# Two attention passes of a mixing layer put into one software pipeline

### Which function is being tuned?

```python
# neighbourhood_attention (x): local scores with a bias, then the context's, one softmax
s_loc = jnp.where(col_valid[:, None, :], s_loc + bias, NEG_INF)
s_ctx = jnp.einsum('brqhd,bkhd->bhrqk', q, kc) * scale
scores = jnp.concatenate([s_loc.reshape(b, h, rows, GRID_W, n_loc), s_ctx], axis=-1)
p = jax.nn.softmax(scores, axis=-1)

def context_attention(q, k, v):
    sc = jnp.einsum('bqhd,bkhd->bhqk', q, k) * dh ** -0.5
    return jnp.einsum('bhqk,bkhd->bqhd', jax.nn.softmax(sc, axis=-1), v).reshape(b, l, h * dh)

def token_mix(hx, hc, ..., with_ctx_out):
    na_x = neighbourhood_attention(qx, kx, vx, kc_h, vc_h, rpb, rows)
    out_x = jnp.concatenate([na_x, pool_x], axis=-1) @ w_out
    if with_ctx_out:
        na_c = context_attention(qc, kc_h, vc_h)
        out_c = jnp.concatenate([na_c, pool_c], axis=-1) @ w_out
```

### What does the change do?

The second call and the border before it are gone: the first mixing layer now makes one call with 8 pairs, of which the first four are heads of x and the last four heads of ctx. `attention` takes the number of keys, and whether there is a bias, as functions of the step. The last mixing layer (`last`) still makes one call with four pairs, and the call of the later latent attention passes constants.

```diff
-            def attention(pairs, keys, biased, bias, scores, ...):
+            def attention(pairs, span, biased, bias, scores, ...):
...
-                blocks = keys // P
+                keys = lambda u: span(u // 2, u % 2)
+                added = [u for u in range(U) if biased(u // 2, u % 2)]
...
-                    return banks[:, 2 * (u % 2):2 * (u % 2) + 2, 0:keys]
+                    return banks[:, 2 * (u % 2):2 * (u % 2) + 2, 0:keys(u)]
...
-                            if biased:
+                            if t in added:
...
-                attention(NA_HEADS // 2, TT, T, lambda pair, q: bias[:, q, 2 * pair:2 * pair + 2, :],
-                          ...
-                if not last:
-                    if not pool:
-                        border(but=S.pool)
-                    attention(NA_HEADS // 2, T, 0, None,
-                          ...
+                heads = NA_HEADS // 2
+
+                def tokens(pair):
+                    return (0, T) if pair < heads else (T, TT)
+
+                def na_scores(pair, m, q):
+                    first, p = tokens(pair)[0] + q * P, pair % heads
+                    return [(qk[head_rows(m), p, first:first + P], qk[head_rows(m), 4 + p, tokens(pair)[0]:TT])]
+
+                def na_values(pair, m, kb):
+                    h = 2 * (pair % heads) + m
+                    return v_na[:, tokens(pair)[0] // P + kb, h * HEAD_DIM:(h + 1) * HEAD_DIM]
+
+                attention(heads if last else 2 * heads, lambda pair, q: TT - tokens(pair)[0], lambda pair, q: T - tokens(pair)[0],
+                          lambda pair, q: bias[:, q, 2 * pair:2 * pair + 2, :], na_scores, na_values, prob, probT, na_out,
+                          lambda pair, buf: buf[:, pair % heads, slice(*tokens(pair))])
```

More of the change, by code:

```diff
@@ L964, in ffn, with attention @@
                 post_norm(layer, 4 * f + 1, 6 * f + 2, n, 0.5)
-            def attention(pairs, keys, biased, bias, scores, values, p_buf, pt_buf, out_at, finish):
+            def attention(pairs, span, biased, bias, scores, values, p_buf, pt_buf, out_at, finish):
                 U = 2 * pairs
@@ L973, in attention, with turned_bank @@
                 b_hi, b_lo = S.o_hi_done.n, S.o_lo_done.n
-                blocks = keys // P
+                keys = lambda u: span(u // 2, u % 2)
+                added = [u for u in range(U) if biased(u // 2, u % 2)]
                 side_by_side = out_at(0, 0)[0].start != out_at(0, 1)[0].start
                 def score(u):
-                    return banks[:, 2 * (u % 2):2 * (u % 2) + 2, 0:keys]
-                def turned_bank():
-                    return banks[:, 4:6, 0:keys]
+                    return banks[:, 2 * (u % 2):2 * (u % 2) + 2, 0:keys(u)]
+                def turned_bank(u):
+                    return banks[:, 4:6, 0:keys(u)]
                 def put_scores(u):
@@ L1005, in attention @@
                             for m in range(2):
-                                for kb in range(blocks):
-                                    mm = e.transpose(turned_bank()[:, m, kb * P:kb * P + P], p_buf[:, u % 2, m, kb * P:kb * P + P], eye[:, :])
+                                for kb in range(keys(u) // P):
+                                    mm = e.transpose(turned_bank(u)[:, m, kb * P:kb * P + P], p_buf[:, u % 2, m, kb * P:kb * P + P], eye[:, :])
                             mm.then_inc(S.flipped.sem, 1)
@@ L1014, in attention @@
                                 e.wait_ge(S.o_lo_done.sem, b_lo + pair - 1)
+                            blocks = keys(u) // P
                             order = [(kb, m) for kb in range(blocks) for m in range(2)] if side_by_side else [(kb, m) for m in range(2) for kb in range(blocks)]
@@ L1024, in attention @@
                             e.wait_ge(S.scored.sem, b_sc + t + 1)
-                            if biased:
-                                local = score(t)[:, :, 0:biased]
+                            if t in added:
+                                local = score(t)[:, :, 0:biased(t // 2, t % 2)]
                                 e.tensor_tensor(local, local, bias(t // 2, t % 2), ALU.add).then_inc(S.biased.sem, 1)
-                                e.wait_ge(S.biased.sem, b_bi + t + 1)
+                                e.wait_ge(S.biased.sem, b_bi + added.index(t) + 1)
                             e.tensor_reduce(stat[:, c:c + 2], score(t), AX.X, ALU.max, negate=True).then_inc(S.topped.sem, 1)
@@ L1036, in attention @@
                             for m in range(2):
-                                pr = p_buf[:, u % 2, m, 0:keys]
+                                pr = p_buf[:, u % 2, m, 0:keys(u)]
                                 mm = e.tensor_scalar(pr, pr, stat[:, 18 + c + m:19 + c + m], None, ALU.mult)
@@ L1052, in attention @@
                             for m in range(2):
-                                mm = e.activation(p_buf[:, t % 2, m, 0:keys], score(t)[:, m, :], ACT.Exp, bias=stat[:, 10 + c + m:11 + c + m],
+                                mm = e.activation(p_buf[:, t % 2, m, 0:keys(t)], score(t)[:, m, :], ACT.Exp, bias=stat[:, 10 + c + m:11 + c + m],
                                                   accum_out=stat[:, 14 + c + m:15 + c + m])
@@ L1064, in attention @@
                                 e.wait_ge(S.mixed.sem, b_mix + u - 1)
-                            e.activation(pt_buf[:, u % 2, :, 0:keys], turned_bank(), ACT.Copy).then_inc(S.turned.sem, 1)
+                            e.activation(pt_buf[:, u % 2, :, 0:keys(u)], turned_bank(u), ACT.Copy).then_inc(S.turned.sem, 1)
                 for of in (S.scored, S.topped, S.exped, S.inverted, S.normed, S.flipped, S.turned, S.mixed):
                     of.n += U
-                if biased:
-                    S.biased.n += U
+                S.biased.n += len(added)
                 S.o_hi_done.n += pairs
@@ L1318, in na_out @@
                     return head_rows(m), q * P
-                def na_values(first):
-                    return lambda pair, m, kb: v_na[:, first + kb, (2 * pair + m) * HEAD_DIM:(2 * pair + m + 1) * HEAD_DIM]
-                attention(NA_HEADS // 2, TT, T, lambda pair, q: bias[:, q, 2 * pair:2 * pair + 2, :],
-                          lambda pair, m, q: [(qk[head_rows(m), pair, q * P:q * P + P], qk[head_rows(m), 4 + pair, :])],
-                          na_values(0), prob, probT, na_out, lambda pair, buf: buf[:, pair, 0:T])
-                if not last:
-                    if not pool:
-                        border(but=S.pool)
-                    attention(NA_HEADS // 2, T, 0, None,
-                              lambda pair, m, q: [(qk[head_rows(m), pair, T + q * P:T + q * P + P], qk[head_rows(m), 4 + pair, T:TT])],
-                              na_values(2), prob, probT, na_out, lambda pair, buf: buf[:, pair, T:TT])
+                heads = NA_HEADS // 2
[10 more added lines that the diff above has]
+                          lambda pair, buf: buf[:, pair % heads, slice(*tokens(pair))])
                 if pe:
@@ L2207, in mla @@
                 pe_wait_all()
-                attention(MLA_HEADS // 2, T, T, lambda pair, q: mask_m[:, q, :].unsqueeze(1).to_broadcast([P, 2, T]),
+                attention(MLA_HEADS // 2, lambda pair, q: T, lambda pair, q: T, lambda pair, q: mask_m[:, q, :].unsqueeze(1).to_broadcast([P, 2, T]),
                           lambda pair, m, q: [(qn[:, 2 * pair + m, q * P:q * P + P], kn[:, 2 * pair + m, :]),
```

### Where does the old version spend its time?

How to read it: one execution, slowest core, us unless ns; L and a number is a source line. 1 busy time by engine, 2 the same in 40 slices (tenths; PEclk the granted TensorE clock), 3 DMA queues, 4 the chain that set the end, 5 groups by cost and what they waited for, 6 DMA issues and landing times. The chain is left out here.

```text
span 3358.5 us, 53925 instructions
## 1 busy us (share of the span) xinstructions
PE 3108.9 (93%) x21948; PEld 2741.9 (82%) x21948; DVE 1706.7 (51%) x2624; ACT 1377.6 (41%) x2238; POOL 216.4 (6%) x304
## 2 busy tenths in 40 slices
PE   6999989789999899997889889997799999989998
PEld 4777858567777688886789889997599999978998
DVE  3332253553322533235655557655575677556765
ACT  3222232532222332224445455544364546444644
POOL 1111014201111000011300000000000000000000
PEclk8999989989999899998989999998799999999999
DMA  7555344025554232253235543544155455543453
GB/s 256 176 163 163 110 126 128 26 98 166 175 169 146 88 100 95 93 160 114 78 117 194 161 156 114 188 152 133 38 176 188 160 170 176 189 142 122 152 195 106
DMA packets 405775, 474.88 MB, mean 141 GB/s; under 512 B 10860, under 2 KB 383164, under 8 KB 405578
## 3 DMA queue, kind: packets, MB, share of 16 engines
q1 hardware_dynamic: 380176, 389.05, 35.9%
q0 software_dynamic: 24544, 82.74, 7.9%
q10 hardware_dynamic: 858, 0.29, 0.0%
HBM read 470.84 MB, written 4.84 MB: 142 GB/s over the span
## 5 line engine op out<-in xcount | busy, mean ns | idle before, releaser
L423 DVE TENSOR_TENSOR w_lo<-w_raw,w_hi 128x1024 fp32r<-128x1024 f32 x734 | 898.4, 1229 | 1298.5 <-ACT w_hi L420 1297.4
L431 PE MATMUL bank<-a_hi,w_hi 128*128 128x256 f32 (+1 forms) x3864 | 1245.6, 322 | 69.7 <-DVE a_lo L1363 16.4
L432 PE MATMUL bank<-a_lo,w_hi 128*128 128x256 f32 (+1 forms) x3864 | 1231.9, 319 | 0.0
L433 PE MATMUL bank<-a_hi,w_lo 128*128 128x256 f32 (+1 forms) x3864 | 1229.5, 318 | 0.0
L420 ACT ACTIVATE w_hi<-w_raw 128x1024 fp32r<-128x1024 f32 x734 | 771.3, 1056 | 1018.5 <-PE bank L433 998.8
L431 PEld LDWEIGHTS bank<-a_hi,w_hi 128*128 128x128 f32 x3864 | 746.2, 193 | 147.3 <-issue 81.7
L433 PEld LDWEIGHTS bank<-a_hi,w_lo 128*128 128x128 f32 x3864 | 743.9, 193 | 50.8
L432 PEld LDWEIGHTS bank<-a_lo,w_hi 128*128 128x128 f32 x3864 | 745.0, 193 | 48.0
L431 PE MATMUL bank<-h_hi,w_hi 128*128 128x256 f32 (+1 forms) x1728 | 544.7, 315 | 0.0
L432 PE MATMUL bank<-h_lo,w_hi 128*128 128x256 f32 (+1 forms) x1728 | 540.0, 313 | 0.0
L433 PE MATMUL bank<-h_hi,w_lo 128*128 128x256 f32 (+1 forms) x1728 | 539.5, 312 | 0.0
(11 more groups left out here) (287 smaller groups left out, 2436.7 us busy)
## 6 DMA issues: line engine op xcount, KB each, us to landing
w_raw<-in_mlp_w SPq DMA_DIRECT2D x128, 1024.0 KB, 5.3
w_raw<-in_w_ffn_gate_up SPq DMA_DIRECT2D x88, 1024.0 KB, 5.2
m_raw<-in_w_mod POOLq DMA_DIRECT2D x128, 512.0 KB, 4.8
w_raw<-in_w_ffn_down SPq DMA_DIRECT2D x32, 1024.0 KB, 6.7
w_raw<-in_gla_w_in SPq DMA_DIRECT2D x24, 1024.0 KB, 5.3
w_raw<-in_w_in SPq DMA_DIRECT2D x16, 1024.0 KB, 5.8
w_raw<-in_ple_w_gate SPq DMA_DIRECT2D x16, 1024.0 KB, 5.1
w_raw<-in_w_ffn_down SPq DMA_DIRECT2D x16, 768.0 KB, 5.6
```

What stands on the lines that cost most here:

```text
L423: e.tensor_tensor(lo, raw, hi.bitcast(F32), ALU.subtract).then_inc(S.lo_ready.sem, 1)
L431: e.matmul(dst, hi, rhs_hi, start=start, stop=False)
L432: e.matmul(dst, hi, rhs_lo, start=False, stop=False)
L433: return e.matmul(dst, lo, rhs_hi, start=False, stop=stop)
```

### How long did it take before?

| | before |
|---|---|
| median of 3 runs | 3363.03 us (3361.87 to 3368.07) |
| the profiled execution: its time, its span | 3360.89 us, 3358.5 us |
| mean granted TensorE clock over the span | 0.951 |
| TensorE busy (PE) | 3108.9 us, 93% |
| TensorE weight loads (PEld) | 2741.9 us, 82% |
| VectorE busy (DVE) | 1706.7 us, 51% |
| ScalarE busy (ACT) | 1377.6 us, 41% |
| GpSimd busy (POOL) | 216.4 us, 6% |

### What did the forecast say?

TensorE sets the time over the whole span, but the tile hand-over between x's and ctx's passes bounds the seam. Gain 5.9 us less 0.4 given back is 5.5: 3363.0 - 5.5 = 3357.5 us, range 3354 to 3361.

### What happened to the run time?

Run time stayed within half a per cent, down by 0.33%.

| | before | after |
|---|---|---|
| median, 20 runs each in turn | 3363.77 us (3354.70 to 3372.92) | 3352.74 us (3345.99 to 3360.87) |
| ratio, 95% interval | | 0.9967 (0.9957 to 0.9977) |
| profiled execution: its time, its span | 3360.89 us, 3358.5 us | 3360.87 us, 3358.6 us |
| mean granted TensorE clock | 0.951 | 0.953 |

The medians differ by 11.0 us (3363.77 - 3352.74). The forecast was 5.5 us less, with a range whose lower end, 3354, lies above the median that came out. The two profiled executions, however, are equally long; the one of after is the slowest of its 20. So a comparison of the two spans says nothing on the change, and the stage has to be read by itself.

A forecast was written before the change was run, and what follows sets the result against it.

The forecast's parts named there:

- the work around the seam: Between x's and ctx's passes engines hand one small tile round; the pipeline drains and refills, and the change removes that once.
- ScalarE would need about 5 us from its copy for x: From the copy ending at 620.15, ctx's third exponential would start near 625.2 instead of 631.10, a gain of 5.9 us.
- 0.4 us would be given back by the write of x's last pair: That write, formerly in the drain, now falls between ctx's steps and takes back about 0.4 us, leaving 5.5 us.
- a changed pattern of idle time might bring a slower stretch of the clock: Ahead of the product with w_out, costing more than 5.5 us: about 3366 us; slower by over 0.2% had chance 0.05.
- nothing behind the stage would change: After the seam ctx's steps keep their old pace and nothing later waits on another thing, so 5.5 us reaches the end.

### Why was the prediction wrong?

The mechanism was right, the size somewhat too small, and the range took no account of how much executions of one program differ. The merged pipeline shortens the attention stage by 6.35 us, and the medians of 20 runs each differed by 11.0 us; the 4.7 us between the two were found in no trace as a gain.

**That the work around the seam (where x's pass ends and ctx's begins) is bound by the engines handing small tiles on, and not by TensorE's load: right.** The attention stage, from the first exponential of x to the first product of the pooling branch, went from 53.8 to 47.4 us with TensorE's busy time over the span as before (3108.9 and 3110.5 us). With only the border taken away and the two passes still issued one after the other, it went to 52.8 us. Of the 6.35 us, 1.05 were the border's; the rest is the drain and refill that follow from program order, together with the slower clock during them.

**That ScalarE would need about 5 us from its copy for x (ending at 620.15 in the times of before) to the exponential of ctx's third step, which would start at 625.2: this term was mis-sized.** The stage of after starts 0.77 us later in its trace; with that taken off, the copy ended at 620.17, as forecast, and the exponential started at 624.57, after 4.4 us. The gain at that point was 6.5 us instead of 5.9. Part of the error is a misreading: ahead of that exponential the prediction counted two more copies for x, and only one was left (1.02 us); the other is ctx's first, which took 0.60 us.

**That 0.4 us would be given back by the write of x's last pair: 0.2 us was, and that it came out so near was luck.** At the last `a_lo` the gain was still 6.35 us (646.52 against 640.94 less 0.77). But the first trace of before has a slow stretch of the clock in this part. From the exponential of ctx's third step to the end of the stage it took 15.90 us, after 16.08 us (641.42 - 625.34), and the second trace of before, at the full clock there as after is, 15.00 us. At an equal clock 1.1 us is given back, and the slow stretch hid 0.9 us of it.

**That a changed pattern of idle time might bring a slower stretch of the clock, the one way named to a slower kernel: in this stage it worked the other way.** The mean granted clock from 615 to 650 us rose from 0.90 to 1.00 of 2.4 GHz. A second trace of the kernel before met one slow stretch there instead of two (0.95), and its stage was 1.2 us shorter. So the seam was worth 5.1 or 6.35 us, by how the clock fell in that execution of before, and the sum of 5.5 us, made without a term for the clock, lies between the two.

**That nothing behind the stage would change, so that the median would fall by 5.5 us and lie within 3354 to 3361 us: this is the step that failed.** It treated the rest of the program as constant. It is not: from the end of the stage to the end of the program two executions of the kernel before differed by 5.3 us, and two of the kernel after by 6.0 us, through the pace of TensorE's matmuls (113 or 118 ns) and a wait for a table that was 5.0 us in one trace of before and 0.7 us in the other. Runs of one kernel spread over 13 to 18 us, while three runs of before had shown 6 us. The kernel before compared with itself came out at 0.9986 (0.9973 to 0.9999), 4.7 us apart in the medians. The kernel after, compared anew, came out at 0.9986 (0.9975 to 0.9997), 3.2 us, where the first comparison had given 0.9967 (0.9957 to 0.9977), an interval that leaves out even the seam's own 6.35 us (0.9981). With the second block left out, the two kernels differed by 5.1 us in their medians, 4 runs each.

**The main cause of the measured outcome** is therefore the drain and refill that the merged pipeline does away with: 6.35 us of the 11.0 in the first pair of traces, 5.1 us where the clock of before fell once and not twice. It is shown by the length of the stage in every trace (53.79 and 52.58 us in two executions of before; 47.44 and 47.47 us in two of after). All 60 runs of before that were made have a mean of 3361.9 us and the 32 of after one of 3354.2 us: 7.7 us, give or take 2.0 at 95%, if the different chips are pooled and the runs taken as independent. The seam's 6.35 us lies inside that, the first 11.0 us does not. I put the excess of the first comparison down to scatter, and the two repetitions support it; it is not excluded that a microsecond or two of it belongs to the change. The traces do not show it. From the end of the stage to the end of the program the two traces of after took 2717.2 and 2711.2 us, the two of before 2711.5 and 2706.2. In the norms behind the product with `w_out` 0.3 us was saved, where the clock was low for 23.9 us instead of 27.3; but the kernel before with a further border, which cut x's own pass in two, had the same 23.9 us and the same 0.3 us, so that is no mark of the merged pipeline.

### What carries over to other kernels?

Two software pipelines of a few short steps each, one behind the other, are worth a single one: to take the barrier away between them gives little (1 us here), to interleave their steps in each engine's program order gives the drain and the refill too (5.1 to 6.35 us in all here, with 8 steps on either side). When a gain is of the size of 0.2%, measure how far the kernel differs from itself before setting a range or believing a ratio, and read the gain from the length of its stage in more than one trace, and not from spans or medians: here the stage of after repeated to 0.03 us and that of before to 1.2 us, with a difference in the clock that the trace shows.

### What did the runs show of the hardware?

TensorE has two paces for one and the same stream of matmuls (float32r, 128x256, with a weight load each), at the full granted clock and without idle time: 113 ns or 118 ns from one to the next. A pace mostly holds from one break in the stream to the next, but not always: near 1981 us of the first trace of before and near 3054 us of that of after it went from 118 to 113 ns with no idle time between. The pace falls differently in executions of the same program. The Trainium skill ("TensorE: Matmul & The Clock Gate", section "Back-to-back issue gap") gives N / 2.4 + 2.5 ns for the gap of an isolated matmul at the full clock, which is 109 ns for 256 columns, an estimate from that page; the streams here, with a weight load to each matmul, have 113 or 118, and the measurement decides. What selects the pace was not tried. Executions of one program also differed by short slow stretches of the clock, which fell once or twice into the same 35 us of the kernel before (1.2 us), and by a wait for one transfer in the second block (0.7 or 5.0 us). How these share out the spread of 13 to 18 us between runs is not shown, as only two executions of each whole kernel were traced.
